# Expert gather and combination in fp32, features laid out as 128k+p, final norm per token, a modulation part moved, gate and up in 512-wide matmuls

## The chip, the core and the metric

The kernel runs on one core of a Trainium2 chip. The metric is device time in microseconds for one launch, from the first to the last instruction and a little around it; three runs of the kernel before gave 1530.97, 1532.53 and 1533.79 us (median 1532.53). The engines are TensorE (PE; its weight loads are listed apart as PEld), VectorE (DVE), ScalarE (ACT), GpSimd (POOL), and SyncE (SP), which here only issues transfers.

## The reference

One step of a two-layer trunk over 128 context tokens and 128 latent tokens (256 token columns, D = 1024 features). Cut to what matters here:

```python
for l in range(2):
    sh1, sc1, g1, sh2, sc2, g2 = silu(c) @ ada_w[l] + ada_b[l]   # 6 parts of 1024, for both streams
    h = rmsnorm(x, norm1_w[l]) * (1 + sc1) + sh1
    x = x + g1 * mixer_l(h)          # l=0: gated recurrence; l=1: attention
    h = rmsnorm(x, norm2_w[l]) * (1 + sc2) + sh2
    scores = sigmoid(h @ w_router)   # 64 experts, top 6 per token
    hid = silu(h @ w_gate[e]) * (h @ w_up[e])          # for each expert e, 1024 -> 256
    routed = sum_e combine[:, e] * (hid_e @ w_down[e]) # 256 -> 1024
    shared = (silu(h @ ws_gate) * (h @ ws_up)) @ ws_down
    x = x + g2 * (routed + shared)
y = rmsnorm(x, final_norm_w)
```

Inputs, weights and outputs are fp32. All 64 experts' weights (3 MB each) are read in each layer.

## The kernel before

It is written engine by engine: each engine has its own instruction list, in the order of the code, and semaphores tie them. Nothing is scheduled by a planner; a position in the code is a position in the engine's queue.

**Layout.** The residual `xT` and the normed `hT` stand with features on partitions: feature 8p+k is on partition p, chunk k (`"(p k)"` in the views). Weight rows come in the same way, so each partition reads contiguous rows. Where a weight's *columns* must land as output features in that layout, its stationary operand is taken with a step of 8: `late[:, h, k::K]` in `project_out` (L1467, the mixer's output matrix), `ws_dn[:, c, k::K]` in `shared_down`, `y[:, j, part, k::K]` in `combine`.

**The recurrence phase (layer 0).** `ROUNDS` lists, for each 512-wide block of the mixer's input weights, how many halves of modulation parts (`ada`, 2 MB of `ada_w` each, 16 matmuls 256 wide) PE takes in that round. Parts 0 and 1 are needed before the first norm; the others follow one half per round. Rounds 0 and 1 carry one half each.

**The experts.** Per layer 32 pairs of experts run in a software pipeline (`down` and `gate_up` in a loop of 2). Tokens of a pair sit in 2 x 48 slots. For pair n, PE does:
- `gather` of pair n+1: token rows `h_tok` times a one-hot matrix, into PSUM banks 6 and 7. `h_tok` holds h as a sum of three bf16 numbers (high, middle, low), so each of 8 feature chunks takes 2 token groups x 3 parts, 96 columns wide: 48 matmuls;
- two transposes of `hid` of pair n (L1617);
- `combine` of pair n-1: result rows `y` (again three bf16 parts) times the transposed one-hot matrix, 256 columns wide, added into banks 0 to 3: 8 chunks x 3 parts = 24 matmuls;
- `turn_hots` (4 small bf16 matmuls), then `down` proper: 8 matmuls, 512 wide;
- `gate_up` of pair n+1: 8 chunks x {gate, up} x 2 experts = 32 matmuls, 256 wide. The two experts of a pair lie in two column halves of the array (64 slots each) and run side by side.

ACT and DVE copy each PSUM result and split y: ACT rounds to bf16 (L543), DVE subtracts (L1177), ACT rounds the rest, DVE subtracts again (L1181). SP reloads `ring` (two buffers, 6 MB each pair) as `gate_up` and `down` free it: L393 waits for `gu`, L397 for `y_ps[1]`.

**The end of a layer.** After the last `combine`, DVE adds g2 * result to `xT` bank by bank (L885), ACT squares (L550), PE sums the squares with a ones matrix (`norm_sums`, result on all partitions), ACT takes the root, DVE the reciprocal of a 128x256 tile (L840) and scales (L842). After layer 0 PE then runs `ada(20)` and `ada(21)` and the attention's projections. After layer 1 the final norm scales every chunk by `final_norm_w`, PE transposes 16 blocks (L1784), ACT and DVE copy them out of PSUM (L543, L1281), and ACT issues both output transfers (L818).

**The start.** SP issues the two x tiles, four `ada` halves with the small `ada_b` load between the second and the third (L430), and the first block of input weights; ACT's queue issues the norm weights and other small loads. DVE waits for all small loads before it takes the first reciprocal.

A matmul of two fp32 operands shows in the trace as two weight loads and two matmul records; a bf16 one, or a transpose of fp32 data, as one of each.

Of the kernel before, what the change touches and what calls it, by code (L numbers as in the profile page):

```python
# [26 lines left out]
P = 128  # L27
# [43 lines left out]
def build(nc, io):  # L71
    ctx = ExitStack()
    with ctx:
# [79 lines left out]
        onehot_t = sc(2 * P, (2, 2, P), BF16)  # L153
# [3 lines left out]
        y = sc(3 * D, (2, 3, D), BF16)  # L157
# [4 lines left out]
        h_rest = xg  # L162
        y_rest = route.rearrange("p n a e -> p (n a e)")[:, 0:D]
        sq = cut(K * NT, (K, NT), at=scratch_at)

        sh_room = y[:, 0].rearrange("p i d -> p (i d)").bitcast(F32).rearrange("p (n a f) -> p n a f", n=3, a=2)
# [22 lines left out]
        lbrow = cut(3 * P, (3, P), at=scratch_at + 4 * D)  # L189

# [20 lines left out]
        y_tok = cut(2 * D, (2, P, K), at=scratch_at + K * NT)  # L211
# [20 lines left out]
        lb_ps, lb_step = sem("lb_in_psum"), sem("lb_shifted_then_exp")  # L232
# [24 lines left out]
        class Moe:  # L257


            def __init__(self, l):  # L260
# [5 lines left out]
                self.h_rest, self.h_mid, self.h_low = s("h_rest"), s("h_mid"), s("h_low")  # L266
# [12 lines left out]
                self.y_high, self.y_rest, self.y_mid, self.y_low = s("y_high"), s("y_rest"), s("y_mid"), s("y_low")  # L279
# [12 lines left out]
        ROUNDS = [(0, [], [], 1), (1, [], [], 1), (2, [], [(0, DECAY)], 1), (3, [], [(0, 0)], 1), (4, [(0, 1)], [(0, 2)], 1),  # L292
# [6 lines left out]
        halves = [("ada", l, j, half) for l, j in parts[2:9] for half in range(2)]  # L299
# [5 lines left out]
        def ada_rounds():  # L305
# [7 lines left out]
            assert finished == 9  # L313

        stages0 = len(stages)
        stages += [("ada", 1, j, half) for j in (3, 4) for half in range(2)]
        stages += [("qkv", n) for n in range(6)]
        stages += [("ada", 1, 5, half) for half in range(2)]
        qkv0 = stages0 + 4

        def stage_source(what):
# [9 lines left out]
            return src.rearrange("(p k) n -> p k n", p=P)  # L331


        rooms = [(n - stages0 + 3) % 5 for n in range(stages0)] + [5, 6, 3, 4, 0, 1, 2, 3, 4, 0, 7, 8]
# [15 lines left out]
        def piece(n):  # L350

            return n % 2, slice(4 * (n // 2), 4 * (n // 2) + 4)
# [7 lines left out]
        def heads(a, g):  # L360
# [4 lines left out]
            (norm_w[:, 0:4:2, :], io["norm1_w"].rearrange("l (p k) -> p l k", p=P)),  # L365
            (norm_w[:, 1:4:2, :], io["norm2_w"].rearrange("l (p k) -> p l k", p=P)),
            (norm_w[:, 4, :], io["final_norm_w"].rearrange("(p k) -> p k", p=P)),
# [13 lines left out]
        def _(sp):  # L381
# [46 lines left out]
            for n in range(2):  # L428
                load_stage(n)
            sp.dma_start(ada_b.rearrange("p l j k -> p (l j) k"),  # L430
                         io["ada_b"].rearrange("l (j p k) -> p (l j) k", p=P, j=6)).then_inc(s_small, 16)
            for n in range(2, 5):
                load_stage(n)
# [388 lines left out]
        def _(dve):  # L822
# [371 lines left out]
            def experts(m):  # L1194
# [8 lines left out]
                def added(k):  # L1203
                    if k % 2 == 0:
                        dve.wait_ge(M.done, k // 2 + 1)
# [606 lines left out]
```

## Time and profile before

| | |
|---|---|
| median of three runs | 1532.53 us |
| the profiled execution: its time / its span | 1534.29 / 1532.5 us |
| PE busy | 1485.4 us, 97% of the span |
| PEld busy | 1056.8 us, 69% |
| DVE, ACT busy | 461.1 us (30%), 440.1 us (29%) |
| DMA, mean rate | 333 GB/s over the span, about 400 in the expert phases |
| mean granted PE clock | 0.989 of full speed |
| the two expert phases | about 297 to 806 us and 997 to 1506 us |

Busy time is the union of an engine's records. Matmul records overlap, since each is drawn until its result is out; the time between the starts of two of them is what one costs when they come back to back. The slices of the page are 38.3 us each.

### The profile page before, as it was taken

The numbers are of one execution on the slowest core, as the hardware profiler recorded it, in microseconds if no ns is written. First come the engines' busy times: TensorE is split into PE (matmuls) and PEld (weight loads), VectorE is DVE, ScalarE is ACT, GpSimd is POOL, SyncE is SP. The second block draws the span as 40 slices with busy tenths as digits, with TensorE's granted clock in tenths as the row PEclk, the third lists the DMA queues.
The fourth block names the chain that finished last, engine by engine and source line by source line (L and its number), as shares of the span: only waits on it lengthen the run. The fifth ranks groups of instructions, "written<-read, shape, count | busy, mean of one in ns | idle before, by whom it ended". The sixth has DMA issues, their size and how long they took to land.

```text
span 1532.5 us, 30939 instructions
## 1 busy us (share of the span) xinstructions
PE 1485.4 (97%) x13231; PEld 1056.8 (69%) x13231; DVE 461.1 (30%) x949; ACT 440.1 (29%) x1093; POOL 3.2 (0%) x17
## 2 busy tenths in 40 slices
PE   5999999999999999999998999999999999999996
PEld 3868779676666767666666859676767666676764
DVE  2244441622222222222223251612222222222224
ACT  2124331323232232322222131422222323222233
POOL 0000000000000000000000000000000000000000
PEclk8999999999999999999999999999999999999997
DMA  9976679489999999999999038469999999999970
GB/s 354 395 271 223 231 275 350 190 334 395 407 386 409 399 405 391 400 399 411 395 394 275 20 124 342 193 240 398 386 407 392 410 396 396 405 393 398 402 306 29
DMA packets 101443, 510.55 MB, mean 333 GB/s; under 512 B 11256, under 2 KB 19600, under 8 KB 52240
## 3 DMA queue, kind: packets, MB, share of 16 engines
q1 hardware_dynamic: 97440, 506.57, 83.7%
q10 hardware_dynamic: 3952, 3.24, 0.6%
q8 instruction: 39, 0.64, 0.2%
q14 instruction: 12, 0.10, 0.0%
HBM read 506.65 MB, written 3.15 MB: 333 GB/s over the span
## 4 chain that ended last, share of the span: by engine, by line
PE 94%; ACT 2%; DVE 2%; DMA 1%; SPq 1%; issue 0%; DVEq 0%; ACTq 0%
PE psum L1288 91%; PE psum L1617 1%; DMA arena<-in_ada_w 1%; ACT arena L543 1%; SPq L388 1%; DVE arena L840 0%; ACT arena L566 0%; PE psum L1499 0%; PE psum L1740 0%; PE psum L1784 0%; DVE arena L842 0%; DVE arena L1181 0%; DVE arena L1177 0%; ACT L554 0%; PE psum L1412 0%
## 5 line engine op out<-in xcount | busy, mean ns | idle before, releaser
L1288 PE MATMUL psum<-arena 128*64 128x256 f32 (+9 forms) x12948 | 1454.9, 335 | 25.5 <-DVE arena L1181 6.8
L1288 PEld LDWEIGHTS psum<-arena 128*64 128x64 f32 (+3 forms) x12948 | 1026.8, 135 | 447.6 <-issue 235.0
L543 ACT ACTIVATE arena<-psum 128x192 f32<-128x192 f32 (+5 forms) x550 | 198.3, 387 | 381.3 <-PE psum L1288 317.9
L1177 DVE TENSOR_TENSOR arena<-psum,arena 128x512 f32<-128x512 f32 x128 | 88.1, 688 | 315.8 <-ACT arena L543 315.8
L543 ACT ACTIVATE arena<-arena 128x512 bf16<-128x512 f32 (+1 forms) x144 | 87.5, 618 | 111.5 <-DVE arena L1177 108.9
L1181 DVE TENSOR_TENSOR arena<-arena 128x512 bf16<-128x512 f32 x128 | 88.7, 693 | 98.0 <-ACT arena L543 98.0
L705 ACT ACTIVATE arena<-psum 128x256 f32<-128x256 f32 x64 | 24.6, 385 | 299.1 <-PE psum L1288 299.1
L1170 DVE SCALAR_TENSOR_TENSOR arena<-arena,psum 128x256 f32<-128x256 f32 x64 | 30.8, 481 | 262.0 <-ACT arena L705 262.0
L1160 DVE COPY arena<-psum 128x192 f32<-128x192 f32 x128 | 39.8, 353 | 95.8 <-PE psum L1288 95.8
L885 DVE SCALAR_TENSOR_TENSOR arena<-psum,arena 128x128 f32<-128x128 f32 x64 | 18.0, 344 | 63.3 <-PE psum L1288 63.3
L550 ACT ACTIVATE arena<-arena 128x512 f32<-128x512 f32 x20 | 12.3, 629 | 73.2 <-DVE arena L885 72.2
L1617 PE MATMUL psum<-arena 128*128 128x128 f32 x128 | 29.9, 316 | 2.0 <-DVE arena L1170 2.0
L543 ACT ACTIVATION_READ_ACCUMULATOR arena<-psum 64x1 f32 x128 | 25.1, 196 | 0.8
L1072 DVE TENSOR_TENSOR arena<-arena 128x192 bf16<-128x192 f32 x64 | 22.5, 352 | 0.1
L1617 PEld LDWEIGHTS psum<-arena 128*128 128x128 f32 x128 | 20.2, 208 | 2.9 <-DVE arena L1170 2.9
L591 ACT ACTIVATE arena<-psum 128x1024 f32<-128x1024 f32 x8 | 8.2, 1025 | 45.0 <-PE psum L1288 45.0
L566 ACT ACTIVATE arena<-arena 128x128 f32<-128x128 f32 x32 | 12.8, 481 | 24.2 <-DVEq L877 16.4
L759 ACT ACTIVATE arena<-psum,arena 128x128 f32<-128x128 f32 x16 | 5.7, 366 | 33.9 <-DVE arena L1241 33.9
L840 DVE RECIPROCAL arena<-arena 128x256 f32<-128x256 f32 x5 | 8.8, 1754 | 19.1 <-ACT arena L554 11.3
L964 DVE TENSOR_TENSOR arena<-arena 128x1024 f32<-128x1024 f32 x12 | 14.1, 1219 | 0.1
L862 DVE STREAM_TRANSPOSE arena<-psum 128x256 f32<-128x256 f32 x12 | 5.3, 445 | 29.3 <-PE psum L1288 29.3
L842 DVE TENSOR_TENSOR arena<-arena 128x512 f32<-128x512 f32 (+1 forms) x15 | 12.2, 866 | 0.2
(142 smaller groups left out, 288.1 us busy)
## 6 DMA issues: line engine op xcount, KB each, us to landing
arena<-in_moe_w_gate SPq DMA_DIRECT2D x64, 2048.0 KB, 9.6
arena<-in_moe_w_up SPq DMA_DIRECT2D x64, 2048.0 KB, 14.1
arena<-in_moe_w_down SPq DMA_DIRECT2D x64, 2048.0 KB, 10.9
arena<-in_ada_w SPq DMA_DIRECT2D x24, 2048.0 KB, 12.6
arena<-in_hgrn_w_in SPq DMA_DIRECT2D x10, 2048.0 KB, 13.7
arena<-in_na_w_qkv SPq DMA_DIRECT2D x6, 2048.0 KB, 17.4
arena<-in_hgrn_w_out SPq DMA_DIRECT2D x1, 4096.0 KB, 13.6
arena<-in_na_w_o SPq DMA_DIRECT2D x1, 4096.0 KB, 13.9
```

Source lines behind the costliest of these rows:

```text
L388: sp.dma_start(room, stage_source(stages[n])).then_inc(stage_in[room_sem[n]], 16)
L543: return act.activation(out, in_, ACT.Copy, **kw)
L705: act.activation(silu[:, j], psum[:, 4, 0:F], ACT.Silu).then_inc(M.silu, 1)
L885: ins = dve.scalar_tensor_tensor(out=xT[:, k, at], in0=psum[:, k // 2, (k % 2) * NT + s * T:(k % 2) * NT + (s + 1) * T], scalar=g[:, k, s: ...
L964: ins = dve.tensor_tensor(dif[d].rearrange("p u (b t) -> p (u b) t", t=size), view, view[:, :, at:at + 1].broadcast_to(shape), ALU.subtract)
L1072: dve.tensor_tensor(hots, slots.unsqueeze(1).unsqueeze(1).broadcast_to(shape), ranks.unsqueeze(3).broadcast_to(shape), ALU.is_equal).then_ ...
L1160: ins = dve.tensor_copy(xg[:, j, 4:8, e * SPACE:e * SPACE + SLOTS], picked(1, e))
L1170: dve.scalar_tensor_tensor(out=hid[:, j], in0=silu[:, j], scalar=slot_w[:, j:j + 1], in1=psum[:, 4, F:2 * F], op0=ALU.mult, op1=ALU.mult). ...
L1177: dve.tensor_tensor(y_rest[:, at], psum[:, 6 + half, :], y[:, j, 0, at], ALU.subtract)\
L1181: ins = dve.tensor_tensor(y[:, j, 2, at], y_rest[:, at], y[:, j, 1, at], ALU.subtract)
L1288: return pe.matmul(out, lhsT, rhs, start=start, stop=stop, skip_group_check=True, **kw)
L1617: ins = pe.transpose(psum[:, 5, c * P:(c + 1) * P], hid[:, j, c::2], ident)
```

## The change

1. `h_tok`, `y`, `onehot_t` and a second copy of the one-hot matrix (`hots32`) are fp32. `gather` becomes 8 chunks x 2 token groups = 16 fp32 matmuls, `combine` 8. The splits into three bf16 parts go; ACT copies half 0 of a result (`result_bank(0)`), DVE half 1. `y` has one buffer in place of two. DVE writes each one-hot matrix twice (fp32 and bf16, the latter for `turn_hots`).
2. Feature 128k+p stands on partition p, chunk k: the stationary operands are `[:, k * P:(k + 1) * P]`, contiguous. Expert weights are still loaded as `(p k)` rows; the token rows for them are put in that order in the ACT copy out of PSUM (`token_bank`, a read with a step of 8). The norm weights and `ada_b` are loaded as rows, transposed by PE (two transposes at the start, behind the small loads) and copied by DVE.
3. `gate_up` takes gate and up of a chunk in one matmul of 512 columns: 16 per pair in place of 32.
4. Rounds 0 and 1 carry no modulation half. Part (1,2) is taken in layer 0's `experts_front`, and part (1,3), which was there, after `experts(0)`, ahead of `norm_sums(2)`. SP's loads of `ada` and `qkv` blocks follow: blocks qkv0+1 and qkv0+2 now wait for `ada(18)` and `ada(19)`.
5. The last `combine` of a pass stands inside `experts_pass`.
6. The final norm: x times the weight is transposed before the norm is known, sums of squares are made per token (2 columns), the root and reciprocal are 128x2, and the scale is applied in the copies to the output tile; ACT writes and sends the context half, DVE the latent half, which SP sends.

```diff
-        h_tok = sc(3 * D, (3, 2, K, P), BF16)
+        h_tok = sc(2 * D, (2, K, P))
+        hots32 = sc(2 * 2 * 2 * SLOTS, (2, 2, 2 * SLOTS))
-        y = sc(3 * D, (2, 3, D), BF16)
+        y = sc(D)
...
-        ROUNDS = [(0, [], [], 1), (1, [], [], 1), (2, [], [(0, DECAY)], 1), ...
+        ROUNDS = [(0, [], [], 0), (1, [], [], 0), (2, [], [(0, DECAY)], 1), ...
...
-            return src.rearrange("(p k) n -> p k n", p=P)
+            return src.rearrange("(k p) n -> p k n", p=P)
...
+        def token_bank(n):
+            return (h_tok[:, n % 2, :, 64 * (n // 2):64 * (n // 2 + 1)],
+                    psum[:, n, :].rearrange("p (q k) -> p k q", k=K))
+        def result_bank(half):
+            return y[:, half * BLOCK:(half + 1) * BLOCK], psum[:, 6 + half, :]
...
             sp.wait_ge(moe[0].sh_used, 1)
+            load_stage(qkv0 - 4)
+            load_stage(qkv0 - 3)
+            sp.wait_ge(moe[0].gu, more * PAIRS + (PAIRS - 1))
             load_stage(qkv0 - 2)
             load_stage(qkv0 - 1)
-            sp.wait_ge(moe[0].gu, more * PAIRS + (PAIRS - 1))
+            sp.wait_ge(moe[0].y_ps[1], more * PAIRS + (PAIRS - 1))
             load_stage(qkv0)
+            sp.wait_ge(*block_used(qkv0 - 4))
             load_stage(qkv0 + 1)
-            sp.wait_ge(moe[0].y_ps[1], more * PAIRS + (PAIRS - 1))
+            sp.wait_ge(*block_used(qkv0 - 3))
             load_stage(qkv0 + 2)
...
@@ ACT, pair_step
-                for half in range(2):
-                    act.wait_ge(M.y_ps[half], n + 1)
-                    at = slice(half * BLOCK, (half + 1) * BLOCK)
-                    copy(y[:, j, 0, at], psum[:, 6 + half, :]).then_inc(M.y_high, 1)
-                    act.wait_ge(M.y_rest, n * 2 + (half + 3))
-                    copy(y[:, j, 1, at], y_rest[:, at]).then_inc(M.y_mid, 1)
+                act.wait_ge(M.y_ps[0], n + 1)
+                copy(*result_bank(0)).then_inc(M.y_sb[0], 1)
...
@@ DVE, one_hots and pair_step
+                for out in (hots32[:, j].rearrange("p a (e s) -> p a e s", e=2), hots):
+                    ins = dve.tensor_tensor(out, slots..., ranks..., ALU.is_equal)
...
-                for half in range(2):
-                    dve.wait_ge(M.y_high, n * 2 + (half + 1))
-                    dve.tensor_tensor(y_rest[:, at], psum[:, 6 + half, :], y[:, j, 0, at], ALU.subtract)...
-                    dve.wait_ge(M.y_mid, n * 2 + (half + 1))
-                    ins = dve.tensor_tensor(y[:, j, 2, at], y_rest[:, at], y[:, j, 1, at], ALU.subtract)
+                dve.wait_ge(M.y_ps[1], n + 1)
+                dve.tensor_copy(*result_bank(1)).then_inc(M.y_sb[1], 1)
...
@@ PE
+            pe.wait_ge(s_small, SMALL)
+            pe.transpose(psum[:, 5, 0:96], ada_rows, ident[0:96, 0:96])
+            pe.transpose(psum[:, 5, 96:136], norm_rows, ident[0:40, 0:40]).then_inc(lb_ps, 1)
...
-                            ins = mm(psum[...], late[:, h, k::K], src[:, h],
+                            ins = mm(psum[...], late[:, h, k * P:(k + 1) * P], src[:, h],
...
@@ gather
-                            for part in range(3):
-                                ins = mm(psum[:, 6 + half, ...], h_tok[:, part, a, 4 * half + i],
-                                         hots[:, a], a == 0 and part == 0, a == 1 and part == 2)
+                            ins = mm(psum[:, 6 + half, ...], h_tok[:, a, 4 * half + i],
+                                     hots32[:, j, a], a == 0, a == 1)
...
@@ combine
-                    for part in range(3):
-                        ins = mm(psum[:, k // 2, ...], y[:, j, part, k::K],
-                                 onehot_t[:, j].rearrange("p a t -> p (a t)"), False, False)
+                    ins = mm(psum[:, k // 2, ...], y[:, k * P:(k + 1) * P], onehot_t[:, j],
+                             False, False)
...
@@ gate_up
-                    for w in range(2):
-                        for e in range(2):
-                            ins = mm(psum[at, 4, w * F:(w + 1) * F], xg[:, j, k, at],
-                                     ring[:, j, 2 * e + w, k * F:(k + 1) * F], ...)
+                    for e in range(2):
+                        ins = mm(psum[at, 4, :].rearrange("p (w f) -> p w f", w=2), xg[:, j, k, at],
+                                 ring[:, j, 2 * e:2 * e + 2, k * F:(k + 1) * F], ...)
```

PE's queue in the loop over pairs, one of its two halves, before. `y_low_0`, `t_sb_0`, `xg_*_0` are semaphores of layer 0: y split done, `hid` transposed and copied, gathered tokens copied; rows of register work are left out by "...".

```order
L1288 MATMUL psum<-arena 128x96 [waits y_rest_0]
L1288 MATMUL psum<-arena 128x96 x23
L1617 MATMUL psum<-arena 128x128 [waits hot_t_0,hid_0]
L1617 MATMUL psum<-arena 128x128
L1288 MATMUL psum<-arena 128x256 [waits y_low_0]
L1288 MATMUL psum<-arena 128x256 x23
...
L1288 MATMUL psum<-arena 64x512 x3
L1288 MATMUL psum<-arena 64x256 [waits xg_dve_0,hid_0,xg_act_0,gu_in1_0]
L1288 MATMUL psum<-arena 64x256 x31
```

The same half of the loop now:

```order
L1285 MATMUL psum<-arena 128x96 [waits y_dve_0]
L1285 MATMUL psum<-arena 128x96 x7
L1617 MATMUL psum<-arena 128x128 [waits hot_t_0,hid_0]
L1617 MATMUL psum<-arena 128x128
L1285 MATMUL psum<-arena 128x256 [waits y_dve_0,y_act_0]
L1285 MATMUL psum<-arena 128x256 x7
...
L1285 MATMUL psum<-arena 64x512 x3
L1285 MATMUL psum<-arena 64x512 [waits xg_dve_0,hid_0,xg_act_0,gu_in1_0]
L1285 MATMUL psum<-arena 64x512 x15
```

Half a gather is 8 matmuls in place of 24, the combination 8 in place of 24, gate and up 16 of 512 columns in place of 32 of 256; the order of the five steps is the same.

PE's queue behind the experts of layer 0, before (the last combination, then sums of squares, then `ada(20)`):

```order
L1288 MATMUL psum<-arena 128x256 [waits y_low_0]
L1288 MATMUL psum<-arena 128x256 x23
L1288 MATMUL psum<-arena 128x256 [waits squares]
L1288 MATMUL psum<-arena 128x256
...
L1288 MATMUL psum<-arena 32x256 [waits ada_turned,stage_in3]
L1288 MATMUL psum<-arena 32x256 x15
```

and now:

```order
L1285 MATMUL psum<-arena 128x256 [waits y_dve_0,y_act_0]
L1285 MATMUL psum<-arena 128x256 x7
...
L1285 MATMUL psum<-arena 32x256 [waits ada_turned,stage_in3]
L1285 MATMUL psum<-arena 32x256 x15
L1285 MATMUL psum<-arena 32x256 [waits stage_in4]
L1285 MATMUL psum<-arena 32x256 x15
L1285 MATMUL psum<-arena 128x256 [waits squares]
```

Two modulation halves stand between the last combination and the sums of squares.

## Rows read from the trace of the kernel before

**Rows 1.** The page, busy time and instructions of each engine

```profile
PE 1485.4 (97%) x13231; PEld 1056.8 (69%) x13231; DVE 461.1 (30%) x949; ACT 440.1 (29%) x1093; POOL 3.2 (0%) x17
```

**Rows 2.** Chain that ended last: start us, us, what; two of the expert pairs

```profile
501.67 15.44 PE psum L1288 x156
517.42 15.44 PE psum L1288 x156
```

**Rows 3.** Busy time by stretch (count), granted clock, DMA share, GB/s: one pair

```profile
499.14:501.20 2.06, 2.06 (x50) 2.06 (x49) 0.48 (x1) 0.94 (x3) 0.00 (x0) 1.00 0.97 390
501.51:504.14 2.63, 2.63 (x26) 2.63 (x25) 0.51 (x2) 0.38 (x1) 0.00 (x0) 1.00 1.02 327
504.38:507.87 3.49, 3.49 (x20) 1.19 (x18) 0.69 (x1) 1.64 (x7) 0.00 (x0) 1.00 0.96 392
507.87:514.88 7.01, 7.01 (x66) 4.42 (x62) 2.25 (x4) 1.60 (x3) 0.00 (x0) 1.00 1.01 428
499.14:514.88 15.74, 15.74 (x160) 10.81 (x158) 4.05 (x8) 4.56 (x13) 0.00 (x0) 1.00 0.99 392
```

**Rows 4.** Waits of SP's queue, 501.67 to 548.91: us in total, times, longest

```profile
SPq L397 <- PE psum L1288: 23.1, 3, 7.7
SPq L393 <- PE psum L1288: 19.2, 3, 6.5
```

**Rows 5.** Groups by line and shape: busy us, mean ns of one, idle before

```profile
L1288 PE MATMUL psum<-arena 128*128 128x96 bf16 x3072 | 142.5, 204 | 0.0
L1170 DVE SCALAR_TENSOR_TENSOR arena<-arena,psum 128x256 f32<-128x256 f32 x64 | 30.8, 481 | 262.0 <-ACT arena L705 262.0
```

**Rows 6.** Weight loads in time (start, us, shape, count) at four places

```profile
51.72 1.46 PEld L1288 LDWEIGHTS psum<-arena 128*32 128x32 f32 x32
53.58 13.68 PEld L1288 LDWEIGHTS psum<-arena 128*128 128x128 f32 x64 [0.41 <-issue]
...
129.09 3.65 PEld L1288 LDWEIGHTS psum<-arena 128*128 128x128 f32 x32 [0.98 <-DVE arena L1009]
...
276.31 2.09 PEld L1288 LDWEIGHTS psum<-arena 128*128 128x128 f32 x18
...
304.28 9.95 PEld L1288 LDWEIGHTS psum<-arena 128*128 128x128 f32 x80 [0.39 <-issue]
```

**Rows 7.** Groups by shape, 129.2 to 132.6 us: the matmuls there

```profile
L1288 PE MATMUL psum<-arena 128*128 128x128 f32 x31 | 3.7, 278 | 0.6 <-DVE arena L1009 0.6
```

**Rows 8.** Busy time by stretch, in the mixer's output projection of layer 0

```profile
234.00:264.00 30.00, 30.00 (x127) 29.89 (x127) 3.49 (x13) 2.49 (x4) 0.00 (x0) 1.00 1.03 405
```

**Rows 9.** Instructions in time, end of layer 1 [idle before <- releaser]

```profile
1508.27 0.69 DVE L1181 TENSOR_TENSOR arena<-arena 128x512 bf16<-128x512 f32 x1 [0.77 <-ACT arena L543]
1509.02 9.22 PE L1288 MATMUL psum<-arena 128*128 128x256 bf16 x40 [3.23 <-DVE arena L1181]
1510.56 1.13 DVE L885 SCALAR_TENSOR_TENSOR arena<-psum,arena 128x128 f32<-128x128 f32 x4 [1.59 <-PE psum L1288]
...
1514.40 1.13 DVE L885 SCALAR_TENSOR_TENSOR arena<-psum,arena 128x128 f32<-128x128 f32 x4 [0.15 <-PE psum L1288]
...
1528.08 0.34 ACTq L818 DMA_DIRECT2D out_prompt<-arena  x1
```

**Rows 10.** Instructions in time, end of layer 0's experts

```profile
809.72 12.60 PE L1288 MATMUL psum<-arena 128*128 128x256 bf16 x104 [3.58 <-DVE arena L1181]
...
818.65 3.18 PEld L1288 LDWEIGHTS psum<-arena 128*32 128x32 f32 x64 [0.33 <-issue]
```

**Rows 11.** Instructions in time, the start

```profile
18.40 1.75 DVE L840 RECIPROCAL arena<-arena 128x256 f32<-128x256 f32 x1 [7.82 <-DMA arena<-in_hgrn_gn_w]
...
29.03 1.94 PE L1288 MATMUL psum<-arena 128*32 128x256 f32 x32 [1.77 <-DMA arena<-in_ada_w]
...
34.46 17.05 PE L1288 MATMUL psum<-arena 128*128 128x256 f32 x64 [3.50 <-ACT arena L566]
```

**Rows 12.** DMA issues by tensor: KB each, median us from issue to landing

```profile
arena<-in_ada_b SPq DMA_DIRECT2D x1, 48.0 KB, 11.4
```

More of the change, by code:

```diff
@@ L298, in build @@
         stages = [("ada", l, j, half) for l, j in parts[:2] for half in range(2)]
-        halves = [("ada", l, j, half) for l, j in parts[2:9] for half in range(2)]
+        halves = [("ada", l, j, half) for l, j in parts[2:8] for half in range(2)]
         for b, _, _, count in ROUNDS:
@@ L312, in ada_rounds @@
                 first += count
-            assert finished == 9
+            assert finished == 8
         stages0 = len(stages)
-        stages += [("ada", 1, j, half) for j in (3, 4) for half in range(2)]
+        stages += [("ada", 1, j, half) for j in (2, 3, 4) for half in range(2)]
         stages += [("qkv", n) for n in range(6)]
         stages += [("ada", 1, 5, half) for half in range(2)]
-        qkv0 = stages0 + 4
+        qkv0 = stages0 + 6
         def stage_source(what):
@@ L376, in build @@
         ]
-        assert (len(small) + 1) * 16 == SMALL and len(lb_router) * 16 == ROUTE
+        assert len(small) * 16 == SMALL and len(lb_router) * 16 == ROUTE
         @block.sync
@@ L426, in stream_experts @@
                 return more
[L428 to L432, printed above, removed]
+            for n in range(5):
                 load_stage(n)
@@ L1204, in added @@
                     if k % 2 == 0:
-                        dve.wait_ge(M.done, k // 2 + 1)
+                        dve.wait_ge(M.done, more * 4 + (k // 2 + 1))
                 residual(mod[:, m, 5], added)
@@ L1211, in _ @@
             experts(0)
+            modulation(9)
             normed(2)
@@ L1612, in down @@
                 if next_expert is not None:
-                    gather(M, n + 1, n, 1 - j)
+                    gather(M, n + 1, n, 1 - j, unread=first)
                 pe.wait_ge(M.hid, n + 2)
@@ L1648, in experts_pass @@
                     shared_down(M)
-                down(M, n0, 0, load0, 2, first=isinstance(r, int))
+                down(M, n0, 0, load0, 2, first=True)
                 gate_up(M, n0 + 1, 1, load0)
@@ L1667, in experts @@
                         experts_pass(M, r + 1)
-                pe.wait_ge(M.y_low, more * PAIRS + PAIRS)
-                combine(M, 1, last=True)
+                return more
             experts_front(0)
             experts(0)
+            ada(18)
+            ada(19)
             norm_sums(2)
```

214 lines of the change are left out of this document (115 added, 99 removed).

## The prediction

> **What bounds the kernel now.** I read the page first: PE is busy 97% of the span, DVE and ACT 30% each [rows 1]. A busy share does not say whether PE is held up, so I went to the chain of waits. In both expert phases it consists of PE alone, one link of 15.44 us per pair of experts, the starts 15.75 us apart (517.42 - 501.67) [rows 2]. Splitting one such period by stretch gives the gather 2.06 us, the combination 2.63, `down` 3.49, gate and up 7.01; the two transposes and the four small matmuls between them take the rest, and PE is busy in all of the 15.74 us [rows 3]. There are 64 pairs (64 uses of L1170) [rows 5], so 64 x 15.75 = 1008 of the 1532.5 us are this one loop.
>
> The transfers come close. Their share is 0.99 at 392 GB/s [rows 3]. But SP waits for PE twice per pair, about 7.7 us for L397 and 6.4 for L393 (23.1 / 3, 19.2 / 3) [rows 4], while PE waits for no transfer in the loop. So PE is the bound, and the stream stands just below it. Whatever lengthens PE's list in the loop is paid 64 times; whatever shortens ACT's or DVE's there is worth nothing, since PE is not waiting for either.
>
> **The change part by part.**
>
> *Gather, on the path.* Before: 48 bf16 matmuls in 2.06 us, 43 ns each [rows 3]. After: 16 fp32 matmuls, each two loads and two matmul records, so 32. What a 96-column fp32 record behind a 128-column fp32 load takes is not in the trace. The neighbours on both sides are. With 128 columns 32 records take 3.65 us, 0.114 each, tail included, so 0.112 [rows 6, 7]. With 64 columns (the router's, together with a few transposes) 18 take 2.09 us, 0.116 [rows 6]. Half the columns do not make it cheaper, so the load sets this pace and not the stream; I take 0.112, which gives 3.58 us: +1.52 per pair, x 64 = +97.3. Lower end: the stream alone. 256 columns cost 0.214 [rows 6], so 96 would cost 0.080: 2.56 us, +0.50 per pair, +32 in all. Upper end: 0.116, 3.71 us, +106.
>
> A bf16 load of 128 columns goes by in 43 ns in the same loop [rows 3] while the fp32 ones hold 112. The Trainium skill (TensorE: Matmul & The Clock Gate, "Weight-path perf modes — Fast Weight Load (FWL) and DoubleRow") says that the fast load is on for a load of 128 weights whose type isn't FP32, and "LDWEIGHTS (loading the stationary operand)" gives columns / 1.2 ns otherwise. By that an fp32 load is estimated at 107 ns and the gather at 3.4 us, 10 us less in the total than by the rows. The trace agrees to within 5 ns. This rule speaks against giving up bf16 in the one place where loads are as long as streams.
>
> *Combination, on the path.* Before 2.63 us for 24 [rows 3]. After 8 fp32 matmuls, 16 records of 256 columns with a contiguous stationary operand: 13.68 / 64 = 0.214 [rows 6], 3.42 us, +0.79. For 62 of the 64 (the last of each layer is counted with the ends below): +49.0. If the record took 0.236, as in rows 8, it would be +71; below 0.214 I see nothing, as this is the pace of every contiguous 256-column fp32 stretch.
>
> *Gate and up.* 64 records of 256 columns, two experts side by side, in 7.01 us; `down` shows what 512-wide ones cost: 16 in 3.49 [rows 3]. 32 of them make 6.98: -0.03 x 64 = -2. The columns streamed are the same. Ends: 0 and -5.
>
> *Splits on ACT and DVE.* In the loop they hide: PE is busy throughout. The copies that stay are shorter than `gate_up`'s 7 us, in which they run, and the single `y` is read to its end before `down` writes banks 6 and 7, by PE's own order. The second one-hot write (192 columns, less than the 0.69 us that 512 take [rows 9], on a DVE busy 4.05 of 15.74 us [rows 3]) hides there too: 0. If that cover failed, its whole price would be some 0.4 us per pair, +26.
>
> *Contiguous stationary operands.* With a step of 8 words the same 256-column fp32 record is slower: 127 records take 30.00 us, 0.236, in the output projection [rows 8], and in the shared down projection (9.95 - 2.06 for the gather behind it) / 32 = 0.247 [rows 3, 6]. Against 0.214 the gain is 0.022 on 128 projection and 32 shared records per layer: 320 x 0.022 = -7.0. Ends: -10.5 (0.033 each) and 0, if the step isn't the reason.
>
> *Modulation halves out of rounds 0 and 1.* A half takes 53.58 - 51.72 = 1.86 us of PE there, back to back with its neighbours [rows 6]: -3.7. Part (1,2) replaces (1,3) in `experts_front`: 0. The two halves of (1,3) now stand between the last combination and the sums of squares of layer 0, where PE waits for DVE and ACT. Combination starts before at 809.72, idle 3.58 before it, for the chain of four splits; `ada(20)` follows at 818.65 [rows 10]. After: PE went idle at 806.1 with `down` done; a copy of 0.7 (as L1181, 0.69 [rows 9]) and two hops lead to 806.9, combination to 810.4, two halves to 814.1, sums (16 records of 0.214) to 817.5: -1. DVE's and ACT's work on the residual is done by 814, so the halves are covered for the larger part. SP's later loads: qkv0+1 is issued only at about 812, behind `ada(18)`, and PE needs it one block (64 x 0.214 = 13.7 us) after it starts the projections, past 835; 2.1 MB at 392 GB/s need 5.4 us. Cost 0; if late, +5.
>
> *Start.* The path is the fourth `ada` half (29.03), then DVE, ACT, and the first projection at 34.46 [rows 11]. The element-wise `ada_b` load, in SP's queue ahead of that half, goes; its packets fill about 1.7 us before it lands (issued at 2.7, 11.4 us to landing, 48 KB) [rows 12]: -1.6. The new wait of PE for the small loads has the sums of squares, and all `ada` halves, queued behind it. Before they had landed by 18.40 at the latest [rows 11]; even then sums (3.4 us) and three halves (5.6) end at 27.4, ahead of the 29.03. Cost 0, at worst +3.
>
> *Final norm.* Before: splits end at 1508.96, residual starts at 1510.56 and ends at 1515.53, output is issued at 1528.08 [rows 9], 12.55 us later. After: PE went idle at 1505.8 (1509.02 - 3.23) with `down` done, so the copy of the second half ends at about 1506.7; the first bank's combination (4 records, 0.9) leads to a residual start near 1507.9: -2.7. Behind the residual: two weighted chunks on DVE 0.85, four transposes 0.45, eight small matmul records 0.9, root and reciprocal on 128x2 0.5, two copies 1.4, and semaphores 0.6: 4.7 in place of 12.55: -7.8. Together -10.5; ends -7 and -13.
>
> Sum: 97.3 + 49.0 - 2 - 7.0 - 3.7 - 1 - 1.6 - 10.5 = +120.5. The profiled execution had a time of 1534.3; +120.5 makes 1654.8. It stood 1.8 above the median of the runs, so the measured median should be near **1653**.
>
> **The rivals.**
>
> *The load hides and the gather streams at 80 ns.* For it: loads of 256-column stretches hide fully (0.214 is the stream of 256). Against: 64 and 128 columns at one pace. Then 64 x (2.56 - 3.58) = -65: 1588.
>
> *The other side: an fp32 one-hot matmul runs in one record, as a transpose does.* Fp32 transposes with the identity show one load and one matmul each. Gather 16 x 0.112 = 1.79 (-0.27), combination 8 x 0.214 = 1.71 (-0.92). PE's period would be 14.5, just above the 15.74 x 392 / 428 = 14.4 that the stream could carry at its best stretch [rows 3]: 64 x -1.19 - 25.8 (all terms outside gather and combination) = -102, 1431, or up to 1507 if the stream holds at 392. The side turns where gather and combination together grow by less than 25.8 / 64 = 0.40 us per pair; below that the change is faster. Against it: every other fp32 matmul here, also those against a ones matrix, has two records, and the program asks for a plain matmul.
>
> *Loads and streams add up.* The Trainium skill (same page, "The mechanism") says that a load overlaps running matmuls only when the row group differs; all of these use all rows. As a mechanism here: 0.112 + 0.080 per record, gather 6.1 us, +164 more: 1817. Against: 256-column records keep the stream's pace with a load before each, and 64 and 128 columns cost alike. The trace does not bear that sentence out.
>
> *A new wait in the loop.* One `y`, one more DVE operation, two longer steps: if ACT's or DVE's list gets in PE's way by 0.5 us per pair, +32: 1685. For it: `down` waits for the copies of gathered tokens, which come later after a longer gather; against: 3.4 us of combination lie between.
>
> **How the numbers follow.** Forecast 82%; gather at the stream's pace 8%; new wait 4%; additive 2%; single records 3%; something else on the fast side 1%. The forecast's own terms, taken at their ends together in part, span 1635 to 1675. The range for 8 in 10 is 1632 to 1676. A change under 0.2% (3 us) can't be told from none here. Faster 0.04, same 0.01, slower 0.95.
>
> **What would show it.** Right: periods of 18.0 us in the chain of waits; 96-column fp32 records about 0.112 apart, 32 per pair, 3.6 us; combination 3.4 us; gate and up still 7.0; PE busy throughout, the DMA share in the loop down to about 0.87; output projection records at 0.214; the residual's end to the output issue about 5 us. Wrong: a period under 17.2 (the gather is cheaper than the load's pace) or over 18.4 (idle on PE, named by its releaser), or the projections still at 0.236.

## The result, and the profile after

The changed kernel takes 1661.71 us (1660.23 to 1664.31, 4 runs); the kernel before, beside it on the same chip, 1533.16 (1530.97 to 1535.13). The ratio is 1.0841, 95% interval 1.0819 to 1.0862: slower by 128.5 us. The forecast was 1653, in a range of 1632 to 1676. The profiled spans are 1532.5 and 1658.9: 126.4 us more, where the sum said 120.5.

The page of after, busy time and instructions, against [rows 1]:

```profile
PE 1619.8 (98%) x9665; PEld 1007.8 (61%) x9665; DVE 335.7 (20%) x799; ACT 329.4 (20%) x892; POOL 3.2 (0%) x17
```

PE has 3566 fewer matmuls and 134 us more work. DVE and ACT lost 125 and 111 us of theirs, of which the loop's time shows nothing. The chain of waits of after (start us, us, what), against [rows 2]:

```profile
504.94 0.24 PE psum L1617 x2
505.19 17.80 PE psum L1285 x100
522.99 0.24 PE psum L1617 x2
523.23 17.80 PE psum L1285 x100
```

Still PE alone. The starts are 18.04 us apart, before 15.75 (the x2 lines are the two transposes of a pair). Here is one such period by stretch, columns as in [rows 3]: gather, combination, `down`, gate and up, and the whole.

```profile
501.34:504.99 3.65, 3.65 (x34) 3.65 (x34) 0.49 (x2) 0.84 (x3) 0.00 (x0) 1.00 0.64 206
505.24:508.70 3.46, 3.46 (x20) 2.95 (x18) 0.36 (x2) 0.37 (x1) 0.00 (x0) 1.00 1.00 421
508.94:512.43 3.49, 3.49 (x18) 1.14 (x16) 0.01 (x1) 1.49 (x6) 0.00 (x0) 1.00 1.00 423
512.43:519.40 6.97, 6.97 (x34) 2.20 (x31) 1.22 (x3) 0.11 (x1) 0.00 (x0) 1.00 0.91 338
504.99:523.03 18.04, 18.04 (x104) 10.34 (x104) 2.33 (x7) 2.92 (x10) 0.00 (x0) 1.00 0.91 349
```

The gather went from 2.06 to 3.65 us (its third column points to the loads: PEld is busy all the time, while in `down` it is busy for 1.14 of 3.49), the combination from 2.63 to 3.46, gate and up from 7.01 to 6.97. Together that is +2.38; the transposes between them gave some 0.06 back (0.30 to 0.24). The granted clock is 1.00 in all, and the DMA share fell from 0.99 to 0.91.

The output projection, against [rows 8], has 140 matmul records in 30 us where there were 127:

```profile
230.00:260.00 30.00, 30.00 (x140) 26.11 (x139) 4.78 (x18) 2.72 (x5) 0.00 (x0) 1.00 1.03 405
```

The end of layer 0's experts, PE in time (start, us, what [idle before <- releaser]), against [rows 10]:

```profile
871.52 3.70 PE L1285 MATMUL psum<-arena 128*128 128x256 f32 x16 [0.89 <-DVE arena L1174]
876.03 1.04 PE L1285 MATMUL psum<-arena 128*32 128x256 f32 x11 [0.81 <-issue]
878.95 10.61 PE L1285 MATMUL psum<-arena 128*32 128x256 f32 x133 [1.87 <-issue]
...
885.82 3.25 PEld L1285 LDWEIGHTS psum<-arena 128*32 128x32 f32 x64 [0.33 <-issue]
```

The first line is the last combination, the two PE lines behind it are two modulation halves, the sums of squares and two more halves; the last line is where the weight loads of `ada(20)` begin. PE stands still for 0.81 and 1.87 us inside the halves, with no semaphore. From the combination's start to `ada(20)` it is now 14.3 us (885.82 - 871.52), before 8.9 in [rows 10]: +5.4.

The end of layer 1 of after, against [rows 9]: combination, residual, reciprocal of the root, output.

```profile
1642.35 3.70 PE L1285 MATMUL psum<-arena 128*128 128x256 f32 x16 [0.89 <-DVE arena L1174]
1643.49 4.23 DVE L891 SCALAR_TENSOR_TENSOR arena<-psum,arena 128x128 f32<-128x128 f32 x16 [1.29 <-PE psum L1285]
...
1646.89 0.66 PE L1798 MATMUL psum<-arena 128*128 128x128 f32 x4 [0.85 <-ACT arena L549]
...
1652.48 0.17 DVE L1274 RECIPROCAL arena<-arena 128x2 f32<-128x2 f32 x1 [4.11 <-ACT arena L818]
...
1654.43 0.35 ACTq L824 DMA_DIRECT2D out_prompt<-arena  x1
```

From the residual's end (1647.72) to the output it is 6.7 us, before 12.55. The last combination itself also got shorter, though it is the fp32 one. PE by stretch (busy, count, granted clock, DMA share, GB/s), before and then after:

```profile
1509.02:1514.20 5.18, 5.18 (x25) 0.50 0.02 5
```

```profile
1642.35:1645.81 3.46, 3.46 (x16) 1.00 0.03 7
```

In the kernel before, PE had waited 3.23 us for the splits, and its 24 bf16 records (the 25th is the next step's) then took some 5.1 us at clock 0.50, where a combination in the loop takes 2.63 at 1.00. Layer 0's last one is the same, behind 3.58 us of waiting. Now the wait is 0.89 us and the clock stays at 1.00.

The start of after, PE in time, against [rows 11]:

```profile
28.83 3.64 PE L1285 MATMUL psum<-arena 128*32 128x256 f32 x32 [4.74 <-DMA arena<-in_ada_w]
34.55 2.05 PE L1285 MATMUL psum<-arena 128*128 128x256 f32 x4 [2.08 <-ACT arena L572]
```

PE by stretch, columns as just above, for that half of after, and then for the same half of before:

```profile
28.83:32.48 3.65, 3.64 (x32) 0.50 1.08 362
```

```profile
29.03:30.98 1.95, 1.93 (x32) 1.00 1.05 388
```

The gating half came only 0.2 us earlier, and then took 3.64 us at clock 0.50 (the 1.2 GHz level), where it had taken 1.94 at 1.00. PE had been idle for 4.74 us before it, and for 1.77 in the kernel before.

### The profile page after: what moved, and what is told of

The parts are those of the page before. It is cut to its first block, busy times and chain, and to the rows that moved or that the text cites. A ratio compares the mean times of both kernels' runs of the same rounds, so it can differ in the third digit from the quotient of the medians.

```text
span 1658.9 us, 22969 instructions
## 1 busy us (share of the span) xinstructions
PE 1619.8 (98%) x9665; PEld 1007.8 (61%) x9665; DVE 335.7 (20%) x799; ACT 329.4 (20%) x892; POOL 3.2 (0%) x17
## 4 chain that ended last, share of the span: by engine, by line
PE 95%; DMA 2%; ACT 1%; DVE 1%; issue 0%; SPq 0%; DVEq 0%; ACTq 0%
PE psum L1285 93%; DMA arena<-in_ada_w 2%; PE psum L1617 1%; ACT arena L549 0%; DVE arena L846 0%; PE psum L1500 0%; PE psum L1742 0%; ACT arena L572 0%; DVE arena L891 0%; PE psum L1798 0%; ACT L560 0%; DVE arena L848 0%; PE psum L1413 0%; PE psum L1745 0%; DVE arena L1019 0%
## 5 line engine op out<-in xcount | busy, mean ns | idle before, releaser
L1285 PE MATMUL psum<-arena 128*64 128x512 f32 (+7 forms) x9380 | 1595.1, 416 | 18.6 <-DMA arena<-in_ada_w 5.5
L1285 PEld LDWEIGHTS psum<-arena 128*128 128x128 f32 (+3 forms) x9380 | 981.9, 159 | 623.8 <-issue 524.3
L549 ACT ACTIVATE arena<-psum 128x256 f32<-128x256 f32 (+4 forms) x484 | 158.9, 358 | 519.6 <-PE psum L1285 413.4
L1174 DVE COPY arena<-psum 128x512 f32<-128x512 f32 x64 | 44.3, 692 | 432.6 <-PE psum L1285 432.6
L1083 DVE TENSOR_TENSOR arena<-arena 128x192 f32<-128x192 f32 (+1 forms) x128 | 39.5, 350 | 0.1
L954 DVE TENSOR_TENSOR_SCAN arena<-arena 128x1024 f32<-128x1024 f32 x4 | 9.0, 2280 | 3.6 <-ACT arena L642 3.6
```

The lines of the kernel that those rows point to most:

```text
L549: return act.activation(out, in_, ACT.Copy, **kw)
L1083: ins = dve.tensor_tensor(out, slots.unsqueeze(1).unsqueeze(1).broadcast_to(shape), ranks.unsqueeze(3).broadcast_to(shape), ALU.is_equal)
L1174: dve.tensor_copy(*result_bank(1)).then_inc(M.y_sb[1], 1)
L1285: return pe.matmul(out, lhsT, rhs, start=start, stop=stop, skip_group_check=True, **kw)
```

## The experiments

The theory: the loss is the two fp32 stretches of the loop. The gather goes at the pace of its loads (the 128 columns of the stationary operand), the combination at that of its stream (the 256 columns that pass through). The rest of the change is a gain of some 24 us (64 x 2.35 = 150 in the loop for those two, 126 in all).

**What paces the gather: half the stream.**

```
-  psum[:, 6 + half, i*2*SLOTS:(i+1)*2*SLOTS], h_tok[:, a, 4*half + i], hots32[:, j, a]
+  psum[:, 6 + half, i*2*SLOTS:i*2*SLOTS+SLOTS], h_tok[:, a, 4*half + i], hots32[:, j, a, 0:SLOTS]
```

> The changed kernel with the gather streaming 48 instead of 96 columns per record: the second expert's tokens of each pair are not gathered. Loads paced (my theory): the records stay 0.112 to 0.114 us apart, 32 take 3.6 us, the period stays 18.0 us and the time stays within 0.3% of the changed kernel (1661.7). Stream paced: a record falls to about 48 / 256 x 0.214 = 0.040 us, the gather to 1.3 us, period 15.7, time near 1661.7 - 64 x 2.3 = 1513. Loads and streams one after the other: 0.040 less per record, 1.3 us per pair, near 1580.

Measured: 1694.93 us (1690.63 to 1698.67), ratio 1.1041 [1.1022, 1.1061]. Slower than the changed kernel with less to stream, which none had expected. The chain of waits has pairs of two lengths:

```profile
436.92 18.93 PE psum L1285 x100
...
511.89 17.76 PE psum L1285 x100
```

By stretch: gather and combination of a short pair, then the combination of a long one. (The last row is of PE alone.)

```profile
507.83:511.44 3.61, 3.61 (x34) 3.61 (x33) 0.48 (x1) 0.94 (x3) 0.00 (x0) 1.00 0.59 188
511.73:515.19 3.46, 3.46 (x19) 2.93 (x17) 0.53 (x2) 0.38 (x1) 0.00 (x0) 1.00 1.00 421
436.70:441.40 4.70, 4.70 (x19) 3.84 (x18) 0.42 (x2) 0.38 (x1) 0.00 (x0) 0.74 1.02 432
436.00:437.00 1.00, 1.00 (x6) 0.50 1.02 426
```

Where the clock is 1.00 the gather takes 3.61 us, with 96 columns it took 3.65, and the period is 18.04 as before: the stream is not what paces it. But in 20 of the 64 pairs (9 in layer 0, 11 in layer 1) the clock falls to 0.50, in 19 of them within 0.8 us of the gather's end, and a combination behind such a fall takes 4.70 in place of 3.46 us. Such a fall costs about 1.6 us, 20 of them 33 of the 38 us by which the span grew. The other 5 lie outside the loop, again with stretches at 0.50: the 96 records ahead of the first pair's transposes take 20.12 and 19.42 us in place of 17.75, and the halves behind layer 0's experts 12.27 in place of 10.61. PE's busy column reads 100% in both kinds of pair, and the loop of the changed kernel has no such fall. So the sign was wrong and the theory stood: loads pace the gather, and streaming less in it was not free for the clock. Why a third of the pairs and not all, the run doesn't tell.

**What paces the gather: half the load.**

```
-  psum[:, 6 + half, i*2*SLOTS:(i+1)*2*SLOTS], h_tok[:, a, 4*half + i], hots32[:, j, a]
+  psum[0:64, 6 + half, i*2*SLOTS:(i+1)*2*SLOTS], h_tok[:, a, 4*half + i, 0:64], hots32[:, j, a]
```

> The changed kernel with the gather's stationary operand cut from 128 to 64 columns, 96 columns still streamed: half of the features are not gathered. Loads paced (my theory): a 64-column load takes about half of 0.112, so the stream of 96 (estimated 0.080 from 0.214 for 256) becomes the limit: the 32 records take about 2.6 us, the period 17.0, time near 1661.7 - 64 x 1.0 = 1595. Stream paced, or a fixed cost per record: no change, 1662. One after the other: 0.056 less per record, 1.8 us per pair, near 1547.

Measured: 1604.79 us, ratio 1.0466 [1.0449, 1.0484], 57 us less than the changed kernel. The gather:

```profile
523.98:526.72 2.74, 2.74 (x34) 2.62 (x32) 0.48 (x1) 0.94 (x3) 0.00 (x0) 1.00 0.56 147
```

2.74 us for 32 records, 0.086 each, where the stream alone was put at 0.080. The period is 17.14 us. With 96 columns streamed, halving the load took 0.91 us from the gather; with whole loads, halving the stream took 0.04. That settles it. Against loads and streams one after the other (1547, 1.8 us per pair) it speaks as clearly.

**The gather alone in bf16 again** (three parts split by ACT and DVE, 48 matmuls, bf16 one-hots; combination left in fp32).

```
-  mm(..., h_tok[:, a, 4*half + i], hots32[:, j, a], a == 0, a == 1)
+  for part in range(3):
+      mm(..., h_tok[:, part, a, 4*half + i], hots[:, a], a == 0 and part == 0, a == 1 and part == 2)
```

> The changed kernel with the gather alone put back to three bf16 parts and bf16 one-hots (48 matmuls of 96 columns); the combination stays fp32. The gather falls from 3.65 to 2.06 us, the period from 18.04 to about 16.46 us; time near 1661.7 - 64 x 1.58 = 1560, plus up to 2 us for the splits in front of each layer's experts. Rival: part of the gain is given back by the transfers, which then have to run at 0.94 instead of 0.86 share: 1560 to 1580.

Measured: 1567.36 us, ratio 1.0216 [1.0199, 1.0234]. The chain of waits:

```profile
501.94 16.21 PE psum L1306 x116
518.47 16.21 PE psum L1306 x116
```

PE by stretch in the final norm:

```profile
1556.00:1560.00 4.00, 4.00 (x21) 0.50 0.00 0
1560.00:1564.00 4.00, 3.03 (x15) 0.50 0.00 0
```

The period is 16.53 us, 1.51 less than 18.04: 97 us, the gather's term. In the loop PE's chain has no wait for a transfer, so the transfers took nothing back. Of the 7 us missing against 1560, 64 x 0.07 = 4.5 are in the loop: the two transposes take 0.31 us per pair again, in place of 0.24. The rest is at the layers' ends. In this profile (its execution took 1570.59 us, the longest of the four) layer 1's end ran at clock 0.50 and was 3.7 us longer (from the last combination's start to the end of the span 20.2, in the changed kernel 16.6). Layer 0's end was 3.4 longer: 2.0 by longer stops of the kind of the 0.81 and 1.87 above (2.65 and 1.99), 1.5 in the records behind them (12.08 in place of 10.61), where the clock was at 0.50 for a while.

**Gather and combination in bf16 again**, all else of the change kept:

```
-  mm(..., y[:, k*P:(k+1)*P], onehot_t[:, j], False, False)
+  for part in range(3):
+      mm(..., y[:, j, part, k*P:(k+1)*P], onehot_t[:, j], False, False)
```

> The changed kernel with gather and combination both put back to three bf16 parts; everything else of the change stays (512-wide gate and up, contiguous stationary operands, moved modulation halves, last combination in the pass, final norm per token). My theory, in which all of the loss is those two terms: period 18.04 - 1.58 - 0.82 = 15.64 us, 64 x 2.40 = 154 less, 2 to 5 back for the splits at each layer's end: 1661.7 - 154 + 8 = 1516, between 1508 and 1522, so faster than the kernel before by about 1%. Rival: the transfers, at 0.99 share in the kernel before, hold the period at 15.75: 1520 to 1525. Rival 2: the small terms of the change are worth nothing by themselves: 1530.

Measured: 1515.63 us (1513.82 to 1516.08), ratio 0.9883 [0.9866, 0.9899], faster than the kernel before. The chain of waits:

```profile
506.93 15.38 PE psum L1319 x124
522.62 15.38 PE psum L1319 x124
```

Two periods by stretch, columns as in [rows 3]:

```profile
506.62:538.00 31.38, 31.38 (x254) 16.39 (x253) 8.10 (x16) 9.11 (x26) 0.00 (x0) 1.00 0.99 400
```

The period is 15.69, 2.35 below the changed kernel's: 64 x 2.35 = 150 us, more than the whole loss. Against the run before it, only the combination and its splits differ: 16.53 to 15.69 us per pair, 1567.4 to 1515.6 in all. So the two terms are all of the loss, and the remaining parts of the change are worth the 18 us by which this kernel beats the one before; the rival in which they are worth nothing (1530) fell. The rival in which the transfers hold the period at 15.75 is not told apart by the period alone (0.06 us), but in the loop PE's chain has no wait for a transfer; the share is 0.99 again, so little is left beyond it.

**The step in the stationary operand: projection and shared down.**

```
-  late[:, h, k*P:(k+1)*P]     ws_dn[:, c, k*P:(k+1)*P]
+  late[:, h, k::K]            ws_dn[:, c, k::K]
```

> The changed kernel with a step of 8 words instead of a contiguous stationary operand in the mixer's output projection and the shared experts' down projection (the same words are read in another order, so features land elsewhere). If the step is what the load costs more for: 0.240 instead of 0.2165 us per record in the projection, 0.246 instead of 0.2195 in the shared one, 256 x 0.0235 + 64 x 0.027 = 7.7 us more, 1669. If the step isn't the reason: no change, 1662.

Measured: 1668.72 us, ratio 1.0892 [1.0877, 1.0907], 7.0 more than the changed kernel, whose interval ends at 1.0862. The projection in 30 us:

```profile
229.00:259.00 30.00, 30.00 (x127) 29.89 (x126) 3.38 (x12) 2.00 (x4) 0.00 (x0) 1.00 1.03 403
```

127 records as in [rows 8], and 140 without the step. Of the whole block of PE records that ends with layer 0's projection the trace has 39.52 us in place of 36.42: 3.10 over 128 records, 0.024 each. The block with the shared down projection has 18.61 in place of 17.75. For two layers that makes 7.9. The profiled spans are only 5.4 apart, since in this execution two stretches that the step doesn't touch were shorter: the first projection block ended 1.5 us earlier, and from the last two transposes of layer 1's pairs to the end of the span it is 23.91 us in place of 24.98.

**The step in the combination.**

```
-  y[:, k*P:(k+1)*P]
+  y[:, k::K]
```

> The changed kernel with a step of 8 words in the stationary operand of the combination (same words, other order). If a step costs any fp32 record of 256 columns the 0.024 us seen in the projection before: 16 x 0.024 = 0.38 us per pair, period 18.4, 1661.7 + 25 = 1686. If the price belongs to the projection alone: no change.

Measured: 1688.36 us, ratio 1.1014 [1.0997, 1.1031], 26.7 more than the changed kernel. The combination:

```profile
526.92:530.85 3.93, 3.93 (x18) 3.82 (x17) 0.58 (x2) 0.38 (x1) 0.00 (x0) 1.00 1.02 432
```

3.93 us in place of 3.46, 0.029 per record, with PEld busy for 3.82 of it in place of 2.95. A contiguous `y` is thus part of why the fp32 combination costs only 0.83 us more than the bf16 one.

**Gate and up in 256 columns.**

```
-  for e in range(2):                 mm(psum[at, 4, :], xg[:, j, k, at], ring[:, j, 2*e:2*e+2, ...], ...)
+  for w in range(2): for e in range(2): mm(psum[at, 4, w*F:(w+1)*F], xg[:, j, k, at], ring[:, j, 2*e+w, ...], ...)
```

> The changed kernel with gate and up as 32 matmuls of 256 columns instead of 16 of 512 per pair of experts. The columns are the same, so gate and up go from 6.97 to about 7.02 us: +3 us, 1665, at most. Rival: the halved number of loads is worth something only in this kernel, whose transfers have room: +5 to +10.

Measured: 1663.28 us, ratio 1.0857 [1.0841, 1.0874], 1.6 more than the changed kernel, within the spread. The stretch:

```profile
529.06:536.08 7.02, 7.02 (x67) 4.42 (x63) 1.23 (x3) 0.00 (x0) 0.00 (x0) 1.00 0.86 337
```

7.02 against 6.97, over 64 pairs the 3 us expected: the half of the loads that goes (4.42 to 2.20 us of PEld) lay under the streams. In the traces each layer's loop grew by 1.5 us. The rival of +5 to +10 fell.

**PE's idle in the modulation halves: no passes for overfull experts.**

```
-  with pe.If(more > 0):
-      with pe.Fori(0, more) as r:
-          experts_pass(M, r + 1)
```

(the same on SP, ACT and DVE)

> The changed kernel without the passes for overfull experts, which never run with these inputs, on all engines: no branch, and no code between it and what follows. If PE's two idle stretches inside the two modulation halves behind layer 0's experts (0.8 and 1.9 to 2.3 us, with no semaphore) are the fetch of instructions from behind the branch: they go, and combination start to next modulation part falls from 14.3 to about 11.5 us; time 1659, 3 us less (1657 to 1660). Rival: the idle is something else in those halves (their weights' transfer): 1662, idle unchanged.

Measured: 1654.60 us (1654.02 to 1654.94), ratio 1.0795 [1.0780, 1.0810], 7.1 less than the changed kernel, where 3 had been expected. PE behind layer 0's experts:

```profile
870.12 14.69 PE L1267 MATMUL psum<-arena 128*128 128x256 f32 x160 [0.89 <-DVE arena L1159]
```

The same 160 records in one piece; in the changed kernel it takes 18.04 us (871.52 to 889.56): -3.35, and both stops are gone. Behind layer 1's experts it is 1.07 less (24.98 to 23.91), but the run with the step has 23.91 there too, with the passes in it, so this can't be put down to them. Of the span's -5.8 the other 1.4 lie in the first projection block and the wait before it, ahead of any such code, and aren't explained by the passes (the same block ended 1.5 us earlier in the run with the step, which has them). The last 1.3 between -5.8 and -7.1 is how far medians and profiled spans differ. The instruction queue's packets over the whole run (number, MB, share), of the changed kernel and of this one:

```profile
q8 instruction: 35, 0.57, 0.1%
```

```profile
q8 instruction: 31, 0.51, 0.1%
```

Two of the 35 lie between 875 and 882 us, at the stops. That leaving the code out takes the stops away is shown; that the fetch of the code behind it is the cause is the reading of these packets.

**The last combination behind the branch again.**

```
   down(M, n0 + PAIRS - 1, 1, ...)
-  combine(M, n0 + PAIRS, 1, last=True)
...
       with pe.If(more > 0): ...
+  combine(M, more * PAIRS + PAIRS, 1, last=True)
```

> The changed kernel with one part undone: the last combination of a layer's experts stands behind the branch over the passes for overfull experts again, as in the kernel before. If the idle stretches of PE in the modulation halves are the fetch of instructions from behind that branch (leaving the passes out took 3.35 us from the stretch behind layer 0's experts and 1.07 from that behind layer 1's), only the part of the fetch that fits into PE's wait of 0.89 us for the copy of the last result is hidden: the stretch from the combination's start to ada(20) falls from 14.3 by 1 to 2 us, the total is 1660 to 1662, at most 2 us less per layer. Rival: placement doesn't matter, the fetches come in the same sum wherever they stand: 1661.7, stretch plus wait unchanged within 0.3 us.

Measured: 1658.18 us, ratio 1.0815 [1.0800, 1.0830], 3.5 less than the changed kernel, with intervals that overlap; 1660 to 1662 had been expected. The profiled spans are 2.0 apart. PE in time:

```profile
872.30 16.37 PE L1285 MATMUL psum<-arena 128*128 128x256 f32 x160 [1.93 <-issue]
```

The first 1.7 us of it by stretch (PE busy, clock, DMA share, GB/s; the clock is a mean, 1.00 up to 872.9 us and 0.50 behind it):

```profile
872.30:874.00 1.70, 1.70 (x6) 0.68 0.05 14
```

The stops moved ahead of the combination: 1.93 us there, of which 0.89 was a wait anyway, and none in the halves. But behind that idle time the clock fell to 0.50 in the combination, whose loads spanned 5.01 us in place of 3.32. From the last transposes before (863.16; in the changed kernel 863.42) to the records behind the halves it is 0.6 us less, not the 1 to 2 that I had expected. At layer 1's end it is 1.1 us less (23.87), which the run with the step shows too without this edit. The stops of 2.68 us are gone, but 1.04 of idle time came ahead of the combination, and the 160 records took 16.37 us in place of 15.36 without stops. If the stops are the fetch, moving it bought little here.

**The same in the bf16 version.**

```
   down(M, n0 + PAIRS - 1, 1, ...)
-  combine(M, n0 + PAIRS, 1, last=True)
...
+  combine(M, more * PAIRS + PAIRS, 1, last=True)
```

> Gather and combination in bf16 parts as in bf16_back, and the last combination behind the branch. In bf16_back PE waits 3.22 us for the chain of splits ahead of the last combination and then idles 0.72 us without a semaphore in the modulation halves of layer 0. Behind the branch the first fetch falls into the 3.22 us: 0 to 1.5 us less than 1515.6, so 1514.1 to 1515.6. Rival: the sum of the fetches is unchanged: 1515.6. Either way faster than the kernel before by over 1%.

Measured: 1512.60 us (1511.51 to 1514.55), ratio 0.9871 [0.9856, 0.9886], 3.0 less than without the move, twice what was expected at most; the two intervals overlap, and the profiled spans are 2.1 apart. PE:

```profile
798.24 15.46 PE L1319 MATMUL psum<-arena 128*128 128x256 bf16 x168 [3.55 <-DVE arena L1207]
```

Here a wait of 3.2 us, for the chain of splits, stands ahead of the combination anyway. It becomes 3.55, and the stop in the halves (0.72) is gone: from the records behind the last transposes to those behind the halves it is 0.5 us less. This has the lowest time of all versions, 1.3% below the kernel before and 9% below the changed one.

## Why the prediction was right, step by step

- *The bound and the views.* Right: PE's list in the loop, read from the chain and one period. The predicted period was 18.0, it is 18.04; of the 128.5 us the loop holds 64 x 2.30 = 147, the rest of the change gives 19 back. The forecast's DMA share of 0.87 for the loop is 0.91 in the pair shown.
- *Gather.* Right in size and cause: 3.58 forecast, 3.65 measured (0.114 per record, halfway between the 0.112 taken and the upper bound's 0.116). The two runs with half a load and half a stream show that the loads set it. The rival of the stream's pace (1588) and that of adding up (1817) fell, as did that of single records, by the 32 records of 96 columns per pair.
- *Combination.* 3.42 forecast, 3.46 measured; the price is shown by the two bf16 runs (16.53 to 15.69 us per pair). That the stream sets it is read from the pace, 0.2165 per record as in the other contiguous fp32 stretches of 256 columns; no run cut its stream. The Trainium skill (TensorE: Matmul & The Clock Gate, "The mechanism") says in one sentence that a load overlaps running matmuls only when the row group differs. Against it speaks 3.46 us for 16 full loads and 16 streams of 256 columns on all rows: PEld is busy for 2.95 of them while PE is busy throughout. The same section also lets a load into the background weight buffer go ahead of running matmuls, and with that the trace agrees.
- *Gate and up, hidden splits, DVE's second one-hot write.* Right: -2 forecast, 7.01 to 6.97; PE never waits in the period.
- *Contiguous stationary operands.* Right: -7.0 forecast, 7.0 by the medians of the run with the step, 7.9 by its traces.
- *New wait in the loop.* None: ACT's and DVE's lists shrank (4.56 to 2.92 us and 4.05 to 2.33 per pair), and the copies of the gathered tokens come in time.
- *Modulation halves out of rounds 0 and 1.* -3.7 forecast. From the first projection block to the block of PE records that holds the output projection it is 198.4 us before (34.46 to 232.85) and 194.3 after (34.55 to 228.83): -4.1.
- *The end of layer 0.* The step "the halves are covered for the larger part", -1, was mis-sized: +1.7 forecast from the combination's start to `ada(20)` (the combination starts earlier, and the halves come in), 5.4 measured. 3.35 of it is what comes with the never-taken passes, shown by leaving them out: without them it is 10.95 us, and the forecast was 10.6. I had read the order and the semaphores; neither shows that code lies between two neighbours in PE's list.
- *The start.* The step "its packets fill about 1.7 us before the half lands: -1.6" was wrong: the half landed 0.2 us earlier, and what came of the idle time before it (4.74 for 1.77 us) was a half at clock 0.50, 1.7 us longer. The first projection starts 0.1 later. This is read from the two traces and not tested by a run. Why the half didn't land earlier stays open; one thing the forecast left out is that SP, without the small load, issues the first block of input weights at 7.8 us, before at 17.3, so that by 29 us the engines had moved 10.59 MB in place of 10.22.
- *Final norm.* -10.5 forecast, about -9.3 from the end of `down` to the end of the span (26.7 to 17.4). What was short is the tail behind the residual, 6.7 for 4.7 us, of which 0.85 is a wait ahead of the first transposes; it is gone in the two runs without the never-taken passes or with the combination behind the branch, and 0.38 to 0.85 us long in the ones that edit the stationary step or gate and up. It was made up for in part by the residual, 4.23 us for 4.97: the forecast kept its length, but before, it followed a combination at clock 0.50.

Short by 5.9 was the sum: +3.7 (layer 0's end), +1.7 (start), +1.2 (norm) and +1.3 (64 x 0.02 in the period) make 7.9, and some 2 us came back, 0.4 of it in the modulation halves and the rest in small stretches that I don't separate. The rest of the 8.7 between 1653 and 1661.7 is 2.1 by which the medians stand further apart than the two profiled spans (128.5 and 126.4), and 0.6 by which the kernel before measured higher in these runs.

## What to carry to other kernels

Count each of an fp32 matmul's two records by what is longer, its load or its stream: with 128 stationary columns and 96 streamed it is the load, 2 x 0.114 = 0.228 us against 3 x 0.043 = 0.129 for three bf16 parts; with 256 streamed it is the stream, 2 x 0.2165 = 0.433 against 3 x 0.110 = 0.329. At both widths three bf16 parts save 0.10 us per fp32 matmul, a factor of 1.8 at 96 columns and 1.3 at 256. Splits on ACT and DVE cost nothing in the loop, where PE is the bound; they do cost at each layer's end, where PE waits for the last of them (3.6 and 3.2 us before, 0.9 now). Taking them out of the loop moves work from engines that wait to the one that doesn't. Judge a bundle of edits apart: here 18 us of good edits were under 146 us of bad ones (1533 to 1516 and 1662 to 1516), and with the last combination behind the branch as well it is 1512.6 us.

## What I had not expected of the hardware

- Less streaming made it slower: with 48 columns per load the granted clock fell to 0.50 in 20 of 64 pairs, though PE reads as busy throughout, which accounts for 33 of the 38 us by which its span exceeds that of the one with 96.
- Code that never runs costs time where it lies between two stretches that do: 3.35 us behind the branch of layer 0, as idle of PE with no semaphore, and packets of the instruction queue beside it.
- An idle stretch is paid twice: 4.7 us of waiting for a transfer, and then a half at clock 0.50, 3.64 us for 1.94. The kernel before paid so at both layers' ends: 3.58 and 3.23 us of waiting, then a combination of some 5.1 us at 0.50, in place of 2.63. In the run with the combination behind the branch 1.93 us of idle were followed by a fall to 0.50 in the records behind it; the stop of 1.87 us in the changed kernel was not.
- A step of 8 words in an fp32 stationary operand costs 0.024 us (projection) to 0.029 us (combination) per record of 256 columns. PEld, which is busy for 26.11 of 30 us in the projection without the step, is busy for 29.89 with it, so the load no longer fits under the stream.
